# A three-block model kernel: two mixers begin with a projection by tokens around the second tile's turn, and ScalarE's copies change their order

## The edit

At the beginning of the even and of the odd mixer, one projection by tokens (`eia`, and the first half of the values, `ov` 0) goes first. Its first tile's first half runs between the turns of tile 0 and tile 1, its second half after the turn of tile 1, and its second tile when all of HT is there. In the even mixer VectorE's put of tile 0 goes ahead of tile 1's addition to X, the weights' order follows, and ScalarE does the sigmoid and softplus of the forget gates ahead of the copies of `ega`.

```diff
+    def norm_toks_pe(e, f, tag, name, w):
+        norm_turn_pe(e, f, tag, 0)
+        e.wait_ge(*at(tag, "act", 0))
+        e.wait_ge(*at(tag, "dve", 0))
+        e.wait_ge(*at("w", *name))
+        b = bank.take(e, name, 0, hold=True)
+        tok_pe(e, b, w[:, 0:4, :], 0, 512, f.HT, 0, 0, True, False)
+        norm_turn_pe(e, f, tag, 1)
+        tok_pe(e, b, w[:, 4:8, :], 0, 512, f.HT, 0, 4, False, True).then_inc(*pe(name, 0))
+        bank.drop(name, 0)
+
+    def second_tok_pe(e, f, name, w):
+        b = bank.take(e, name, 1)
+        tok_pe(e, b, w, 0, 512, f.HT, 1).then_inc(*pe(name, 1))
+        pe.leave("w", *name)
...
     def post_norm_dve(...):                       # put_first=True for the even mixer
+        if put_first:
+            norm_put_dve(e, f, tag, slot, 0, 0)
         post_x_dve(e, o, f, tag, 1)
-        norm_put_dve(e, f, tag, slot, 0, 0)
+        if not put_first:
+            norm_put_dve(e, f, tag, slot, 0, 0)
...
     def second_pe(e):
-        norm_pe(e, m.even, "even")
+        norm_toks_pe(e, m.even, "even", ("eia",), ring.tile(1024, 512, "eia"))
...
     def even_sync(e):
-        for n, name in enumerate(("qa", "lf", "ia", "ga", "qb", "kb", "vb")):
+        for n, name in enumerate(("ia", "qa", "lf", "ga", "qb", "kb", "vb")):
...
     def even_pe(e):
         features(e, "even")
-        for n, name in enumerate(("eqa", "elf", "eia", "ega")):
+        second_tok_pe(e, m.even, ("eia",), ring.tile(1024, 512, "eia"))
+        for n, name in enumerate((None, "eqa", "elf", "ega")):
             ada_sum_pe(e, 29 + n)
-            if n < 2:
+            if n == 0:
+                continue
+            if n < 3:
                 feats_pe(e, name, (name,), ring.tile(1024, 512, name), 4, FE.HT)
...
     def even_act(e):
+        for t in range(2):
+            e.wait_ge(*at(("eia",), t))
+            e.activation(FE.ia[:, t, :], bank(("eia",), t), ACT.Copy).then_inc(*act("eia", "out"))
+            act.leave("bank", ("eia",), t)
         copy_feats_act(e, "eqa", ...)
         copy_feats_act(e, "elf", ...)
-        copy_toks_act(e, "eia", ...)
-        copy_toks_act(e, "ega", lambda t, p: e.activation(FE.ga[:, t, :], p, ACT.Silu))
         ...                                       # sigmoid, abs, exp, ln: "e softplus"
+        copy_toks_act(e, "ega", lambda t, p: e.activation(FE.ga[:, t, :], p, ACT.Silu))
...
     def ffn_pe(e, layer):
-            norm_pe(e, m.odd, "odd")
+            norm_toks_pe(e, m.odd, "odd", ("ov", 0), ring.tile(1024, 512, "ov", 0))
...
     def odd_sync(e):
+        ring.load(e, wio[:, 1024:1536], 1024, 512, "ov", 0)
         ring.load(e, wio[:, 3072:3088], 1024, 16, "gates")
         ...
     def odd_pe(e):
         features(e, "odd")
+        second_tok_pe(e, m.odd, ("ov", 0), ring.tile(1024, 512, "ov", 0))
         w = ring.tile(1024, 16, "gates")
...
-        for hf in range(2):
-            toks_pe(e, ("ov", hf), ("ov", hf), ring.tile(1024, 512, "ov", hf), FO.HT)
+        toks_pe(e, ("ov", 1), ("ov", 1), ring.tile(1024, 512, "ov", 1), FO.HT)
...
     def odd_act(e):                               # values(hf): the copies of ("ov", hf)
+        values(0)
         ...
-        for hf in range(2):
-            copy_toks_act(e, ("ov", hf), ...)
+        values(1)
```

More of the change, by code:

```diff
@@ L955, in post_x_dve, with post_norm_dve @@
                                    op1=ADD).then_inc(*dve(tag, "x", t, hf))
-    def post_norm_dve(e, o, row, f, tag, slot, between=(), last=None, parts=((0, 0), (0, 1), (1, 0))):
+    def post_norm_dve(e, o, row, f, tag, slot, between=(), last=None, parts=((0, 0), (0, 1), (1, 0)),
+                      put_first=False):
         for hf, t in parts:
@@ L2557, in second_dve @@
             e.tensor_tensor(mx, mx, SG[hf][:, 1, :, :], ADD).then_inc(*dve("mx"))
-        post_norm_dve(e, "out2", 2, m.even, "even", 3, (lambda e: ada_step_dve(e, 28), lambda e: ada_step_dve(e, 29)))
+        post_norm_dve(e, "out2", 2, m.even, "even", 3, (lambda e: ada_step_dve(e, 28), lambda e: ada_step_dve(e, 29)),
+                      put_first=True)
         end(dve, "dve", "second")
@@ L2573, in even_sync @@
     def even_sync(e):
-        for n, name in enumerate(("qa", "lf", "ia", "ga", "qb", "kb", "vb")):
+        for n, name in enumerate(("ia", "qa", "lf", "ga", "qb", "kb", "vb")):
             if n < 4:
                 ada_load(e, 30 + n)
-            ring.load(e, wie[:, 512 * n:512 * n + 512], 1024, 512, "e" + name)
+            c = 512 * ("qa", "lf", "ia", "ga", "qb", "kb", "vb").index(name)
+            ring.load(e, wie[:, c:c + 512], 1024, 512, "e" + name)
         out_sync(e, "oute", T["even_w_out_3"][0], ((1024, 0),), 34)
@@ L2693, in even_act @@
         features(e, "even")
+        for t in range(2):
+            e.wait_ge(*at(("eia",), t))
+            e.activation(FE.ia[:, t, :], bank(("eia",), t), ACT.Copy).then_inc(*act("eia", "out"))
+            act.leave("bank", ("eia",), t)
         copy_feats_act(e, "eqa", 4, lambda j, p: e.activation(FE.qa[:, j, :], p, ACT.Copy))
         copy_feats_act(e, "elf", 4, lambda j, p: e.activation(FE.lf[:, j, :], p, ACT.Copy))
-        copy_toks_act(e, "eia", lambda t, p: e.activation(FE.ia[:, t, :], p, ACT.Copy))
-        copy_toks_act(e, "ega", lambda t, p: e.activation(FE.ga[:, t, :], p, ACT.Silu))
         own(e, act)
@@ L2891, in odd_sync @@
             ring.load(e, wio[:, 512 * g:512 * g + 512], 1024, 512, "oqk", g)
-        for hf in range(2):
-            ring.load(e, wio[:, 1024 + 512 * hf:1536 + 512 * hf], 1024, 512, "ov", hf)
+        ring.load(e, wio[:, 1536:2048], 1024, 512, "ov", 1)
         for hf in range(2):
@@ L2992, in odd_act, with values @@
     def odd_act(e):
+        def values(hf):
+            copy_toks_act(e, ("ov", hf), lambda t, p: e.activation(FO.VX[:, t, 4 * hf:4 * hf + 4, 0:128], heads(p, 4), ACT.Copy))
+        values(0)
         e.wait_ge(*at("olf"))
@@ L3009, in odd_act @@
             e.activation(cof, cof, ACT.Silu).then_inc(*act("oqk", "silu"))
-        for hf in range(2):
-            copy_toks_act(e, ("ov", hf), lambda t, p: e.activation(FO.VX[:, t, 4 * hf:4 * hf + 4, 0:128], heads(p, 4), ACT.Copy))
+        values(1)
         wf = FO.W[:, :, :].rearrange("p i t -> p (i t)")
```

## The computation

```python
for layer in range(DEPTH_3):                 # 0: even mixer, 1: odd mixer
    h = modulate(x, norm_mix_g[layer], sh_m, sc_m)      # rms norm, scale, shift
    y = even_mixer(...) if layer % 2 == 0 else odd_mixer(...)
    x = x + g_m * y
    ...                                                 # the FFN

def even_mixer(h, w_in, lb, norm_g, w_out):
    p = jnp.matmul(h, w_in)
    qa, fa, ia, ga, qb, kb, vb = jnp.split(p, splits, axis=-1)
    log_f = ...  log_sigmoid(fa) ...         # forget gates
    k_a = (1.0 - lb_h) * jax.nn.sigmoid(-fa)
    o_a = hgrn2_scan(qa, log_f, k_a, ia)
    o_a = head_rmsnorm(o_a, norm_g) * jax.nn.silu(ga)
    o_b = stick_breaking(qb, kb, vb)
    return jnp.matmul(jnp.concatenate([o_a, o_b], -1), w_out)

def odd_mixer(h, w_in, conv_w, conv_b, gate_b, norm_g, w_out):
    p = jnp.matmul(h, w_in)
    qk, v, og, gates = jnp.split(p, ..., axis=-1)
    ...                                      # conv on q and k, gates, mLSTM scan
```

## Where the time went without the edit

| | before |
|---|---|
| median of 3 runs | 2599.48 us (2595.81 to 2600.21) |
| the profiled execution's own time, its span | 2586.49 us, 2584.4 us |
| PE busy | 2304.2 us (89%) |
| DVE busy | 866.4 us (34%) |
| ACT busy | 414.3 us (16%) |
| POOL busy | 106.9 us (4%) |
| mean granted TensorE clock | 0.946 of full speed |

### Its profile

How to read it: one execution, slowest core, us unless ns; L and a number is a source line. 1 busy time by engine, 2 the same in 40 slices (tenths; PEclk the granted TensorE clock), 3 DMA queues, 4 the chain that set the end, 5 groups by cost and what they waited for, 6 DMA issues and landing times. The chain is left out here.

```text
span 2584.4 us, 25393 instructions
## 1 busy us (share of the span) xinstructions
PE 2304.2 (89%) x9924; PEld 1353.9 (52%) x9924; DVE 866.4 (34%) x1763; ACT 414.3 (16%) x894; POOL 106.9 (4%) x74
## 2 busy tenths in 40 slices
PE   6988989888899888888878999889779999989998
PEld 5555634333343333333326778656648774647873
DVE  4554312211122111111127525463656401342301
ACT  1112111111111111111102321212131001221100
POOL 1000000000000000000000000000200000000000
PEclk9988799999999999999998999989999999999999
DMA  8754458999989999999977741277236643423441
GB/s 320 268 196 166 170 231 318 382 412 404 412 305 382 409 411 404 408 412 407 412 305 274 251 164 50 75 283 261 74 129 232 216 155 123 143 85 122 171 146 58
DMA packets 212254, 655.49 MB, mean 254 GB/s; under 512 B 8518, under 2 KB 13182, under 8 KB 195540
## 3 DMA queue, kind: packets, MB, share of 16 engines
q1 hardware_dynamic: 208368, 647.86, 66.0%
q0 software_dynamic: 1712, 3.60, 0.4%
q10 hardware_dynamic: 2004, 1.67, 0.2%
HBM read 652.05 MB, written 1.05 MB: 253 GB/s over the span
## 5 line engine op out<-in xcount | busy, mean ns | idle before, releaser
L1561 PE MATMUL ps<-w,XE 128*64 128x512 f32 x1536 | 358.4, 621 | 68.8 <-DMA w<-in_w_gate_up 65.3
L779 PE MATMUL ps<-HF,w 128*128 128x256 f32 x1408 | 309.5, 383 | 1.8 <-DVE CF L2853 1.8
L779 PEld LDWEIGHTS ps<-HF,w 128*128 128x128 f32 x1408 | 270.3, 192 | 41.6 <-issue 4.5
L1561 PEld LDWEIGHTS ps<-w,XE 128*64 128x64 f32 x1536 | 124.6, 142 | 288.4 <-issue 281.8
L1591 DVE TENSOR_TENSOR T<-ps,BB 128x512 f32<-128x512 f32 x64 | 44.3, 692 | 614.8 <-PE ps L1561 614.8
L611 DVE SCALAR_TENSOR_TENSOR AUX<-w,CS,AUX 128x512 f32<-128x512 f32 (+1 forms) x228 | 169.8, 745 | 8.1
L795 PE MATMUL ps<-w,AF 128*128 128x512 f32 x352 | 151.6, 593 | 1.8 <-DVE AF L2875 1.8
L779 PE MATMUL ps<-HT,w 128*128 128x256 f32 x640 | 148.3, 391 | 5.5 <-DVE dqk L2294 3.7
L795 PE MATMUL ps<-w,HT 128*128 128x512 f32 (+1 forms) x352 | 151.4, 586 | 0.3 <-DVE S L1406 0.3
L1632 PE MATMUL ps<-GR,AT 128*64 128x512 f32 x256 | 117.9, 615 | 29.3 <-DMA AUX<-in_w_down 28.9
L1632 PE MATMUL ps<-w,AT 128*64 128x512 f32 x512 | 121.9, 619 | 21.6 <-DMA w<-in_w_down 18.4
(11 more groups left out here) (568 smaller groups left out, 2621.2 us busy)
## 6 DMA issues: line engine op xcount, KB each, us to landing
w<-in_w_gate_up SPq DMA_DIRECT2D x96, 2048.0 KB, 16.2
w<-in_w_down SPq DMA_DIRECT2D x32, 2048.0 KB, 19.1
w<-in_ada_w SPq DMA_DIRECT2D x24, 2048.0 KB, 8.0
w<-in_ffn_w_in SPq DMA_DIRECT2D x20, 2048.0 KB, 8.0
w<-in_w_in SPq DMA_DIRECT2D x17, 2048.0 KB, 9.8
GR<-in_w_gate_up SPq DMA_DIRECT2D x16, 2048.0 KB, 18.5
AUX<-in_w_gate_up SPq DMA_DIRECT2D x16, 2048.0 KB, 23.1
GR<-in_w_down SPq DMA_DIRECT2D x16, 2048.0 KB, 10.2
```

The source lines that it names most:

```text
L779: ins = e.matmul(out_, w[:, k, c:c + n], HT[:, k, :], start=k == 0, stop=k == kc - 1, skip_group_check=True)
L1561: ins = e.matmul(b[j * n:j * n + n, :], FM.XE[:, side(x), 4 * kh + k, j * n:j * n + n], ring.tile(512, 1024, "gu", ex_, h, kh, x[0])[:, k, ...
```

## Timing with the edit

New time over old: 0.9967, so close to no change.

| | before | after |
|---|---|---|
| median of 20 runs each | 2597.03 us | 2589.94 us |
| ratio after to before, 95% interval | | 0.9967, 0.9956 to 0.9978 |
| the profiled execution's own time, its span | 2586.49, 2584.4 us | 2590.69, 2588.6 us |
| mean granted TensorE clock | 0.946 | 0.942 |

The ratio makes the change 0.33% or 8.6 us faster (2597.03 times 0.0033; 5.7 to 11.4 by the interval); the two medians differ by 7.1 us. The two profiled executions stand the other way round: that of before was faster than every one of the 20 timed runs (2591.72 at best). Spans of single executions therefore say nothing here. What can be compared is the length of one stage, from one of its events to another.

What follows compares the result with a forecast made beforehand. Both places were taken as bound by TensorE's row of projections, broken where it waits for the norm or ScalarE. The even mixer's 6 us plus the odd mixer's 2.5 made 8.5 us saved, so 2591 us, range 2584 to 2597.

Steps and rivals of the forecast that it cites:

- The gates' chain: Even mixer, gates: sigmoid and softplus, 8.06 us, run under ega; level 1's scores come earlier, nearer 2 us: about 6 net.
- The turn's gain: Even mixer's beginning: one tile of eia, 6.95 us, around tile 1's turn gains some 6 us, despite 1.4 of delay.
- the new standstill: Even mixer's beginning: sums 29 and 30 run back to back, so TensorE stands still some 7 us and the gain is gone.
- The last projection: Even mixer: the last projection ends about 2 us later than before, with eqa again running from a standstill.
- The odd mixer: Odd mixer's beginning: ov fills part of the turn; 1.5 us from overlap and 1 from less slow products, 2.5 saved.
- the overlap: Odd mixer's beginning: ov filling part of the turn saves 1.5 us, though tile 1's turn waits behind ov.
- fewer slow products: Odd mixer: less slow products save 1 us; the 96 short products took 23.73 us before.

## Afterwards

### Why the prediction was right, and where its sizes were off

The main cause is the order of ScalarE's copies: sigmoid and softplus of the forget gates, 8 us of ScalarE's time, moved from behind the last projection by tokens (`ega`) to under the projections. With that order alone in the kernel before, the kernel ran at 0.9965 of before (0.9948 to 0.9981), as fast as the whole change at 0.9967 (0.9956 to 0.9978). The even stage, from the start of tile 0's turn ahead of the even mixer to the start of tile 0's turn ahead of the FFN, shrank from 207.3 to 197.5 us by it.

- **The gates' chain.** It was forecast that the chain's 8.06 us leave the path and that level 1's scores come about 5 us earlier and nearer to 2 us long, 6 us net. After the change they came 5.0 us earlier and took 1.95 us instead of 3.48, so 6.5 us were gained up to their end. That step held. The even stage as a whole gained 4.5 us (202.8 against 207.3), since in the profiled execution level 5's scores and the projection behind them took 10.4 us, before 8.7.
- **The turn's gain and the new standstill.** It was forecast that eia in the hole of the turn gains about 6 us and that sums 29 and 30, now back to back, make TensorE stand for some 7 us while VectorE adds up tile 30. The trace shows 7.62 us, ended by VectorE. With the turn alone and ScalarE in its old order the even stage was 4.0 us longer than before (211.3), and the ratio 1.0014 (0.9996 to 1.0031). With sum 29 moved ahead of eia's second tile, so that this tile stands between the two sums, the standstill was 0.64 us and the kernel ran at 0.9929 (0.9904 to 0.9954). The step of the standstill held: the change gave up about as much as it brought to a wait that one moved line removes. Only the gain was smaller in the profiled execution, 4.0 us: sum 29 and eia together were done 20.7 us after tile 0's turn began, where before sum 29 was done after 10.9 us and eia took another 13.7. In the kernel with the turn alone it was 5.5.
- **The last projection.** It was forecast to end about 2 us later, though the terms named (6 gained, 7 lost) make 1; it ended 3.0 us later. By the trace, 4.0 were gained and 7.6 lost to the standstill, sum 30 behind it took 1.0 longer, and eqa 1.7 less (14.68 against 16.42). eia's first eight instructions, forecast at full speed (half of one tile's 6.95, some 3.5 us), took 5.37 us at a granted clock of 0.68; in two executions of the same instructions they took 3.67 at 1.00. That alone does not explain the miss: in one of these two, the kernel with the turn alone, the last projection still ended 2.7 us later, as eqa took 15.93 there. How the slow products fall in one execution was not foreseen.
- **The odd mixer.** Forecast 2.5 us: 1.5 from the overlap and 1 from fewer slow products. This term was mis-sized. With the odd part alone the stage, from tile 0's turn ahead of the odd mixer to that ahead of the second FFN, was 153.5 us, against 154.1 (ScalarE's order alone) and 154.2 (the even turn alone) in two kernels with the old odd mixer: 0.6 us. The 96 short products took 21.08 us there against 22.36 and 22.39, so fewer slow products among them gave 1.3, and the overlap gave nothing: ov's first eight instructions wait for ScalarE's put of tile 0 and took 5.40 us in front of tile 1's turn. Where they ran at full speed (3.70, in the kernel with sum 29 moved ahead), the stretch from tile 0's turn to the first product with SEL, behind the values' projections, was 68.4 us instead of 70.1; with the old odd mixer it was 70.6. So the forecast's 2.5 was near the better case, and the worse one was what two of three profiles showed. The ratio of the odd part alone, 0.9993 (0.9975 to 1.0011), proves neither.
- **The sum.** The forecast total of 8.5 us met the measured 8.6, and in part by luck: the interval reaches from 5.7 to 11.4, the odd mixer's 2.5 is not borne out, and the traced stages give 4.5 (even) + 0.3 (odd) = 4.8 for the one profiled execution. Slow products, matmul instructions below the full clock, can make up the difference of 3.8: that execution had 3.4 us of them in two stretches of the even stage (eia's first eight, level 5) and 1.7 in ov's first eight that the kernel with sum 29 moved ahead did not have. That most timed runs had fewer of them would close the sum; it is not shown, as only one execution of a kernel is traced.

### What to carry to other kernels

Two dependent steps of one engine that go through another engine need work between them: before an order is changed, look for what hid the round trip, and move the first step ahead of the work that is left (here one moved line, about 10 us by the two ratios, 0.9967 and 0.9929). Another way, to have VectorE add up tile 30 before it puts sum 29 away, was not tried. On an engine that works in order, put what others wait for ahead of copies that nobody waits for yet (here ScalarE, 0.9965 by this alone). And where stretches vary by more than the effect between executions, compare a stage from event to event in several kernels that share it, and not the spans.

### What the runs showed of the hardware

TensorE's clock in the same stretch is not the same in every execution. The windows of TensorE (start:end, length, busy and count, granted clock, DMA share, GB/s) for the first eight instructions of eia, the projection that fills the turn's hole, in the changed kernel and in the kernel with the even turn alone:

```profile
1739.60:1745.00 5.40, 5.34 (x10) 0.68 0.82 311
```

```profile
1748.90:1752.60 3.70, 3.67 (x9) 1.00 1.05 403
```

Ahead of both TensorE had done the same: the projection before the mixer at full speed (13.98 us), eight transposes, and 1.95 us of nothing. One ran at full clock, the other at a mean of 0.68, which lies between the two levels of 2.4 and 1.2 GHz, so the clock changed within the stretch. The Trainium skill, "TensorE: Matmul & The Clock Gate", section "What's actually happening", says that the number of slow products at a kernel's start varies between runs of one kernel; the 5.37 against 3.67 us of the same instructions here, in the middle of two kernels, agree. An idle of 4.32 us ahead of tile 1's turn in the kernel before was followed by the low level, 0.50, and one of 1.95 us not always.

In ScalarE's chain of the gates, sigmoid, exp and ln each had a table load of 1.28 us ahead of them (1796.83, 1800.15 and 1802.51 in the changed kernel); abs, between sigmoid and exp, had none. The Trainium skill, "ScalarE: Activation LUTs", section "What ACT_TABLE_LOAD costs", gives about 1283 ns for it, which agrees, and some 1380 ns more for a drain. Here the whole gap between two activations around a load was 1.31 us (1800.13 to 1801.44, over the load at 1800.15), which leaves no room for the 1380 ns, so by this trace the 8 us chain is four activations and three loads with nothing between them.
